# A hybrid attention block on eight cores: the own tokens' copy summed earlier on GpSimd, a front in six loads, a last projection in two column halves

### What is the reference?

```python
xn = rmsnorm(h, attn_norm_w[l])
proj = xn @ w_in[l]
hq, hf, hv, hg, cq, ckv, kr, kidx, widx, mq, gate_logits = jnp.split(proj, split_at, axis=-1)
o_a = hgrn2_mix(hq, hf, hv, lb_all[l])               # gated linear recurrence, 4 heads
o_b = dsa_mix(...)                                   # sparse attention: top 128 keys by an index score
o_c = mem_cross(mq, mem, mem_norm_w[l], w_mem_kv[l]) # attention over 256 memory rows
gates = jax.nn.sigmoid(gate_logits).reshape(B, T, N_BRANCH, D)
merged = (gates[:, :, 0] * (o_a @ w_br_hgrn[l]) + gates[:, :, 1] * (o_b @ w_br_dsa[l])
          + gates[:, :, 2] * (o_c @ w_br_mem[l]))
h = h + merged @ w_out[l]
m = rmsnorm(h, mlp_norm_w[l])
h = h + jnp.square(jax.nn.relu(m @ w_mlp_up[l])) @ w_mlp_down[l]
return rmsnorm(h, final_norm_w)
```

### What was edited?

Three parts. First, on GpSimd `xq` is summed after one remainder instead of two, and the inverse root of the tokens' mean squares comes before the second half of the second small unit's remainder is made, which moves behind it. Second, the front is six pieces of 512 KB instead of eight: weights' row blocks 0 to 3, tokens' 0 to 1, tokens' 2 to 3, weights' 4 to 7, tokens' 4 to 5, tokens' 6 to 7. Third, the last projection sums into two banks of 256 columns, a left and a right one, with matmuls of 256 columns. In its last group the four units are laid out anew, so that units 0 and 1 hold all the rows of the left columns and units 2 and 3 those of the right ones; the last unit is loaded by two DMAs of 512 KB, and TensorE starts on its first half alone. VectorE and ScalarE then work by column halves as well, the sum of squares has two parts that TensorE adds, and the last scaling is shared: the left half on VectorE, the right half on ScalarE.

```diff
-FRONT = (("w", 0, 2), ("x", 0, 1), ("x", 1, 2), ("w", 2, 4), ("x", 2, 4), ("w", 4, 8), ("x", 4, 6), ("x", 6, 8))
+FRONT = (("w", 0, 4), ("x", 0, 2), ("x", 2, 4), ("w", 4, 8), ("x", 4, 6), ("x", 6, 8))
...
+LAST = ("down", GROUPS - 1)
...
+    if name == "down":
+        return [(name, side) for side in SIDES] if at[0] == 0 else []
...
+            elif step == LAST and n == count // 2 - 1:
+                units.append((step, n, ("full", ("down", "left"))))
...
-                at = width // 2 if step == ("sm", 0, 0) else 0
+                at = width // 2 if step == ("sm", 0, 0) or n == len(UNITS) - 1 else 0
+                if n == len(UNITS) - 1:
+                    sp.dma_start(slots[s][:, 0:at], stream[n][:, 0:at]).then_inc(last_half_in, 16)
                 sp.dma_start(slots[s][:, at:width], stream[n][:, at:width]).then_inc(slot_in[s], 16)
...
             link(pool.memset(minus_half, -0.5))
-            split(2)
+            split(1)
             pool.wait_ge(x_lo_made, KT)
             pool.tensor_tensor(xq[:], x_hi[:, :, 0:Q].bitcast(f32), x_lo[:, :, 0:Q].bitcast(f32), ALU.add).then_inc(xq_made, 1)
             split(1)
             taken(pool, ("ms",))
             rsqrt(x_rs, x_ms).then_inc(x_rstd, 1)
-            split(2)
+            split(3)
...
-                    packed(step, ("down",), lambda kk, g=g: of_rows(uT[:, g, :], kk), N, first=g * KT, total=GROUPS * KT)
+                    hw = N // 2
+                    for n in range(UNITS_OF["down"]):
+                        if step == LAST:
+                            right, k0 = n // 2, n % 2 * 4
+                            key = ("down", SIDES[right])
+                            for kk in range(4):
+                                if n == UNITS_OF["down"] - 1 and kk < 2:
+                                    pe.wait_ge(last_half_in, 16)
+                                    w = slots[slot_of[FIRST[step] + n]]
+                                else:
+                                    w = weights(step, n)
+                                for side in range(2):
+                                    ws = (kk * 2 + side) * hw
+                                    last = pe.matmul(bank_of(key)[side * Q:(side + 1) * Q, 0:hw], of_rows(uT[:, g, :], k0 + kk),
+                                                     w[:, ws:ws + hw], start=False, stop=k0 + kk == KT - 1)
+                        else:
+                            w = weights(step, n)
+                            for kk in range(2):
+                                for right, key in enumerate(("down", side) for side in SIDES):
+                                    for side in range(2):
...
-            act.wait_ge(y_ready, 1)
-            act.activation(gated[:], h1[:], ACT.Square, scale=D ** -0.5, accum_out=y_ss).then_inc(y_squared, 1)
+            for right, side in enumerate(SIDES):
+                cs = slice(right * N // 2, (right + 1) * N // 2)
+                taken(act, ("down", side))
+                act.activation(gated[:, cs], h1[:, cs], ACT.Square, scale=D ** -0.5,
+                               accum_out=y_ss[:, right:right + 1]).then_inc(y_squared, 1)
+            act.wait_ge(y_rstd, 1)
+            act.wait_ge(weighed, 1)
+            act.activation(res[:, N // 2:N], res[:, N // 2:N], ACT.Copy, scale=y_rs).then_inc(res_ready, 1)
...
-            full(dve, ("down",))
-            take(dve.scalar_tensor_tensor(h1[:], bank_of(("down",))[:], h_r2, h1[:], ALU.mult, ALU.add), ("down",))
-            taken(dve, ("down",))
-            dve.memset(newton[:, 0:1], 0.0).then_inc(y_ready, 1)
             dve.wait_ge(final_in, 16)
-            link(dve.tensor_tensor(res[:], h1[:], final_row[:], ALU.mult))
+            for right, side in enumerate(SIDES):
+                key, cs = ("down", side), slice(right * N // 2, (right + 1) * N // 2)
+                full(dve, key)
+                take(dve.scalar_tensor_tensor(h1[:, cs], bank_of(key)[:, 0:N // 2], h_r2, h1[:, cs], ALU.mult, ALU.add), key)
+                taken(dve, key)
+                last = dve.tensor_tensor(res[:, cs], h1[:, cs], final_row[:, cs], ALU.mult)
+                if not right:
+                    link(last)
+            last.then_inc(weighed, 1)
```

More of the change, by code:

```diff
@@ L112, in banks_of @@
         return [("qir",), ("qn",)]
-    if name in ("pv", "down"):
+    if name == "pv":
         return [(name,)] if at[0] == 0 else []
+    if name == "down":
+        return [(name, side) for side in SIDES] if at[0] == 0 else []
     return [step]
@@ L149, in last_bank @@
     if name == "down":
-        return ("down",) if at[0] == GROUPS - 1 else None
+        return ("down", "right") if at[0] == GROUPS - 1 else None
     if name in SPREAD_OVER_TWO:
@@ L381, in hybrid_block @@
     h_ss, h_ms, h_r2 = stats(1), stats(1), stats(1)
-    y_ss, y_ms, y_rs = stats(1), stats(1), stats(1)
+    y_ss, y_ms, y_rs = stats(2), stats(1), stats(1)
     def own(h):
@@ L429, in hybrid_block @@
             sem("merged_ready"), sem("h_squared"))
-        y_ready, y_squared, y_mean, y_rstd, res_ready, stored = (
-            sem("y_ready"), sem("y_squared"), sem("y_mean"), sem("y_rstd"), sem("res_ready"), sem("stored"))
+        weighed, y_squared, y_mean, y_rstd, res_ready, stored = (
+            sem("weighed"), sem("y_squared"), sem("y_mean"), sem("y_rstd"), sem("res_ready"), sem("stored"))
         def full(e, key):
@@ L522, in _ @@
                 load(n)
-            sp.wait_ge(res_ready, 1)
+            sp.wait_ge(res_ready, 2)
             sp.dma_start(out, res[:]).then_inc(stored, 16)
@@ L964, in _ @@
                            ahead={} if at[0] else {1: lambda: h1_half(1)})
-                elif name in ("hss", "yss"):
-                    pe.wait_ge(h_squared if name == "hss" else y_squared, 1)
+                elif name == "hss":
+                    pe.wait_ge(h_squared, 1)
                     free(step)
-                    filled(pe.matmul(bank_of(step)[:, 0:1], fold, h_ss if name == "hss" else y_ss, start=True, stop=True),
-                           step)
+                    filled(pe.matmul(bank_of(step)[:, 0:1], fold, h_ss, start=True, stop=True), step)
+                elif name == "yss":
+                    free(step)
+                    for right in range(2):
+                        pe.wait_ge(y_squared, right + 1)
+                        last = pe.matmul(bank_of(step)[:, 0:1], fold, y_ss[:, right:right + 1], start=not right, stop=right == 1)
+                    filled(last, step)
                 elif name == "uT":
@@ L977, in _ @@
                     if g == 0:
-                        free(("down",))
-                    packed(step, ("down",), lambda kk, g=g: of_rows(uT[:, g, :], kk), N, first=g * KT, total=GROUPS * KT)
+                        for side in SIDES:
+                            free(("down", side))
+                    hw = N // 2
[18 more added lines that the diff above has]
+                                    for side in range(2):
+                                        ws = (kk * 2 + side) * N + right * hw
+                                        last = pe.matmul(bank_of(key)[side * Q:(side + 1) * Q, 0:hw],
+                                                         of_rows(uT[:, g, :], 2 * n + kk), w[:, ws:ws + hw],
+                                                         start=g == 0 and n == 0 and kk == 0, stop=False)
+                        done_with(last, step, n)
         @block.scalar
@@ L1479, in _ @@
             dve.wait_ge(y_rstd, 1)
-            dve.tensor_scalar(res[:], res[:], y_rs, None, ALU.mult).then_inc(res_ready, 1)
+            dve.tensor_scalar(res[:, 0:N // 2], res[:, 0:N // 2], y_rs, None, ALU.mult).then_inc(res_ready, 1)
 def shape_constants(core):
@@ L1568, in weight_units @@
             made[step] = by_rows_of_halves(up[:, n * D:(n + 1) * D])
+        elif step == LAST:
+            turned = down[n * D:(n + 1) * D].reshape(KT, P, D)[list(ROWS_OF_HALVES)].reshape(2, 4, P, 2, 2, N // 2)
+            made[step] = [turned[k0, :, :, :, right].transpose(1, 0, 2, 3).reshape(P, UNIT)
+                          for right in range(2) for k0 in range(2)]
         elif name == "down":
```

4 lines of the change are left out of this document (2 added, 2 removed).

### What did one profiled run look like?

How to read it: one execution, slowest core, us unless ns; L and a number is a source line. 1 busy time by engine, 2 the same in 40 slices (tenths; PEclk the granted TensorE clock), 3 DMA queues, 4 the chain that set the end, 5 groups by cost and what they waited for, 6 DMA issues and landing times.

```text
span 273.8 us, 3343 instructions; the slowest of 8 cores (267.5 to 273.8 us)
## 1 busy us (share of the span) xinstructions
PE 237.1 (87%) x1317; PEld 137.5 (50%) x1317; DVE 113.5 (41%) x217; ACT 87.1 (32%) x163; POOL 61.6 (23%) x48
## 2 busy tenths in 40 slices
PE   0599549999999999999799999899999999965571
PEld 0378416767455646765789664655533333311120
DVE  1378300228699999998961014813100000000003
ACT  3387140652853830618044304621101011000001
POOL 0003083930681490030365720000000000000000
PEclk9999968999999999999999999999999999999998
DMA  5999999998999989479099999999999999999950
GB/s 111 273 353 298 339 330 323 327 314 300 287 294 336 294 273 306 186 266 336 17 294 300 324 333 328 354 333 332 341 350 340 332 352 330 317 308 356 328 230 38
DMA packets 13343, 80.66 MB, mean 295 GB/s; under 512 B 1616, under 2 KB 1936, under 8 KB 4624
## 3 DMA queue, kind: packets, MB, share of 16 engines
q1 hardware_dynamic: 13328, 80.45, 89.6%
HBM read 80.18 MB, written 0.26 MB: 294 GB/s over the span
## 4 chain that ended last, share of the span: by engine, by line
issue 42%; DVE 23%; PE 19%; DMA 8%; SPq 4%; POOL 2%; ACT 1%; POOLq 0%
DMA slot<-in_stream 8%; PE bank L649 5%; DVE work L1350 4%; DVE stat L1349 4%; PE bank L630 4%; PE bank L632 4%; PE bank L631 4%; DVE b L1329 2%; SPq L492 2%; DVE mn_lo L1376 2%; DVE lev L1363 2%; POOL w_lo L544 2%; DVE A L1383 1%; DVE bo L1328 1%; PE bank L679 1%
## 5 line engine op out<-in xcount | busy, mean ns | idle before, releaser
L544 POOL TENSOR_TENSOR w_lo<-slot,w_hi 128x1024 fp32r<-128x1024 f32 (+1 forms) x17 | 41.0, 2419 | 71.0 <-ACT w_hi L1006 71.0
L649 PE MATMUL bank<-slot,xq 128*64 128x512 f32 (+1 forms) x160 | 35.9, 591 | 6.9 <-POOL xq L562 6.9
L649 PE MATMUL bank<-slot,uT 128*64 128x512 f32 x128 | 30.1, 601 | 10.3 <-DMA slot<-in_stream 10.3
L548 POOL TENSOR_TENSOR stat<-stat 128x2 f32<-128x2 f32 (+3 forms) x5 | 5.6, 1112 | 118.6 <-DVE stat L1478 110.9
L649 PE MATMUL bank<-slot,hT 128*64 128x512 f32 x128 | 28.5, 595 | 0.0
L1006 ACT ACTIVATE w_hi<-slot 128x1024 fp32r<-128x1024 f32 (+1 forms) x18 | 18.4, 1043 | 27.6 <-PE bank L632 15.3
L1472 DVE SCALAR_TENSOR_TENSOR h<-bank,stat,h 128x512 f32<-128x512 f32 x1 | 0.8, 750 | 63.4 <-PE bank L649 63.4
L649 PEld LDWEIGHTS bank<-slot,uT 128*64 128x64 f32 x128 | 8.3, 136 | 30.7 <-DMA slot<-in_stream 15.5
L649 PEld LDWEIGHTS bank<-slot,xq 128*64 128x64 f32 x160 | 11.1, 144 | 24.6 <-issue 16.1
L630 PE MATMUL bank<-w_hi,x_hi 128*128 128x512 f32 (+2 forms) x64 | 22.9, 359 | 0.0
L630 PE MATMUL bank<-x_hi,w_hi 128*128 128x512 f32 x32 | 14.2, 442 | 9.8 <-DVE x_lo L1223 9.7
(11 more groups left out here) (260 smaller groups left out, 383.5 us busy)
## 6 DMA issues: line engine op xcount, KB each, us to landing
slot<-in_stream SPq DMA_DIRECT2D x67, 1024.0 KB, 17.6
xr<-in_x SPq DMA_DIRECT2D x3, 512.0 KB, 10.2
slot<-in_stream SPq DMA_DIRECT2D x2, 640.0 KB, 24.9
memr<-in_mem SPq DMA_DIRECT2D x1, 1024.0 KB, 27.1
slot<-in_stream SPq DMA_DIRECT2D x2, 488.0 KB, 11.9
slot<-in_stream SPq DMA_DIRECT2D x1, 976.0 KB, 21.3
slot<-in_stream SPq DMA_DIRECT2D x2, 256.0 KB, 6.7
xr<-in_x SPq DMA_DIRECT2D x2, 256.0 KB, 7.8
```

The source lines that it names most:

```text
L544: pool.tensor_tensor(lo, whole, hi.bitcast(f32), ALU.subtract).then_inc(split_done, 1)
L548: return pool.tensor_tensor(rs, ms, minus_half[:, 0:rs.shape[-1]], ALU.pow)
L649: last = pe.matmul(bank_of(key)[side * Q:(side + 1) * Q, at:at + width], lhs(n * ks + kk), w[:, ws:ws + width], start=kx == 0, stop=kx == ...
```

### How fast was the old version?

| what | us |
|---|---|
| median of 3 runs | 273.12 (272.96 to 297.84) |
| the profiled execution: its own time | 275.88 |
| its span, slowest core (core 0), from the first instruction to the last | 273.8 |
| spans of the cores 0 to 7 | 273.8, 269.4, 267.5, 272.0, 271.8, 267.7, 269.8, 272.4 |
| busy: PE, DVE, ACT, POOL | 237.1, 113.5, 87.1, 61.6 |
| moved by DMA | 80.66 MB, 295 GB/s over the span |

### What was expected?

It took TensorE's wait for GpSimd's `xq`, with the low clock behind it, to delay VectorE's chain and the end. 273.12 less 6.3 (shift) and 1.7 (end) gave 265.1 us; 8-in-10 range 262.5 to 268.8.

### Did it help?

The kernel now needs 3.0% less time.

| | before | changed |
|---|---|---|
| median of 6 runs each | 273.76 us | 265.07 us (264.9 to 266.81) |
| ratio to before, 95% interval | | 0.9702 (0.9665 to 0.9739) |
| the same once more, another comparison | 275.26 us | 266.98 us; 0.9712 (0.9684 to 0.9739) |
| profiled execution; span of its slowest core | 275.88; 273.8 us | 265.1; 263.0 us |

The changed kernel is faster: 2.98% of 273.76 are 8.2 us. The two profiled executions stand 10.8 us apart, more than that, because the one shown of before lay 2.1 us above its median and the one of after at its median. In some executions of either kernel some cores show a lower granted clock and the time is some per cent longer (295.87 us in one of before, with 0.81 to 0.90 on four cores); ratios, intervals and differences are taken from the others.

What follows compares the result with a forecast made beforehand.

Steps and rivals of the forecast that it cites:

- the hole on `xq`: TensorE waits 6.9 us for GpSimd's `xq` before the gate parts; 16 matmuls behind it take 6.19 us, elsewhere 3.65.
- the shift: ("sm", 1, 1) on TensorE starts 6.3 us earlier, at 42.55 instead of 48.83; 8.4 us at most.
- the end: Work around and after the last unit's landing gets 1.7 us shorter, between 0.7 and 2.0; 0.95 from its split load.
- The front: Larger first pieces delay TensorE's first matmul to 13.6 and the end of ("sm", 0, 1) to 34.1: 3.05 us lost.
- What is late next: With `xq` early, the second small unit's second-half remainder, behind the inverse root, is ready at 42.35, just before ("sm", 1, 1).
- the bound of 36.64: With no loss in the front, the second small unit's arrival holds ("sm", 1, 0) until 36.64 us.
- Passing on in full: Time won before VectorE's first scan at 76 us reaches the end undiminished, since the DMA has 12.4 us idle.
- Rival B: Loads set the time, so the shift is absorbed and only the end's 1.7 us remain: 271.4 us; chance 0.10.
- D: Rival: the last unit's split load lands late, so the end gains nothing: 266.8 us; chance 0.04.
- A: Rival: the front's half clock lasts 9 busy us, not 5.2; shift 4.4 us, time 267.0 us; chance 0.18.
- C: Rival: full clock never comes before ("sm", 0, 1) is done; ("sm", 1, 1) 8.8 us later, time 280.2 us; chance 0.04.
- The offset: The profiled 275.88 us stood 2.76 us above the median, so the 8.0 us gain was subtracted from 273.12.

Runs made afterwards that it cites:

- e4: The changed kernel with the old front of eight pieces, run twice: ratios 0.9647 and 0.968 to the kernel before.
- e1: The kernel before with only GpSimd's new order, old front and old last projection: 268.18 us against 276.49, ratio 0.9735.
- e6: The changed kernel with GpSimd's inverse root back behind the whole remainder of the second small unit: 266.73 us, ratio 0.9662 to before.
- e3: The kernel before with only the last projection's column halves, old front and old order: ratio 0.9961 to before.
- e5: The changed kernel with its last unit loaded whole by one DMA: 267.54 us against 266.98 for the changed kernel; ratio 0.9728 to before.
- e7: The changed kernel with 14 matmuls on a constant tile ahead of TensorE's first real one: 266.7 us, ratio 0.9702 to before.

### Why the prediction came out right, step by step

The time (265.1 forecast, 265.07 measured) and the cause are right: the hole on `xq` was the price, its removal passed through, and the sum of 8.0 us stands against 8.2. But the sum is right by two errors that cancel in part: the shift was taken 1.0 to 1.5 us too small (6.3, where the runs show 7.3 to 7.75) and the end 0.5 to 0.6 too large. That the medians agree to 0.03 us is luck: the changed kernel's own median was 266.98 in another comparison, and the one of before, 273.12 where the forecast started, is 273.76 by all six runs.

- **The front** was the wrong term: a loss of 3.05 us, a first matmul at 13.6, the end of ("sm", 0, 1) at 34.1. On the slowest core the first matmul came at 11.91, and the gate parts began at 32.61. Two steps failed. The first is the landing of the first MB, 12.1: I read it on one of the two cores of before where the fourth piece came last (ScalarE takes it between 7.7 and 13.0 us, 10.0 on average). On the changed kernel's slowest core ScalarE takes the second piece, with which the first MB is there, at 10.35 (8.9 on average over the cores):

```profile
10.35 2.63 ACT L1057 ACTIVATE x_hi<-xr,col 128x512 fp32r<-128x512 f32 x4 [2.14 <-DMA xr<-in_x]
```

From there to the first matmul are 1.56 us, where I had 1.5. The direction was right (first matmul 2.2 us later than before on average, 0.9 to 1.0 later than in e4); the second mistake was to let that loss through to ("sm", 0, 1). I took "the rest is the same work" with only the 0.82 us wait in return. e4 shows what comes back: from the first matmul to the gate parts the cores take 21.4 and 21.6 us on average with eight pieces, and 20.1 and 20.5 with six. The edit costs nothing measurable, and I had its lower bound, no loss at all, in the range.

- **The shift** therefore is nearer to the 8.4 us that I gave as its maximum than to the 6.3 that I took: 7.75 us on the mean of the cores' first scans (74.30 to 66.55), 7.3 by the ratio of e1. It is made of a start of the gate parts 5.7 us earlier and 2.06 us of matmuls that no longer run behind a hole (5.71 on average before, 3.65 now). The rule that ("sm", 1, 1) starts 8.45 us after ("sm", 0, 1) ends held: 32.68 to 40.99 is 8.3.
- **What is late next** was named rightly in part. With the old front the arrival of the second small unit does hold ("sm", 1, 0) on some cores, as the bound of 36.64 said; e1's 35.52 is that case. The step that I watched, the root and the second half, costs nothing (e6).
- **Passing on in full**: no wait of TensorE on a DMA up to 230 us, and the slack before 140 us is still there. Rival B fell with e1: the first scans come 7.1 us earlier on average there, and the ratio gives 7.3. The two cores that I read for it do not show it, as the one that begins the scan 3.16 us earlier comes to its last unit 6.2 us earlier, twice as much.
- **The end** was too large: 1.7 us, against 1.1 by e3, or 0.56 for the halves and 0.65 for the rest by e5. I had 0.95 and 0.73. The 0.95 was not there to be had: TensorE waits only 0.50 us in front of its last unit, and its own matmuls stay, so a start without a wait wins no more than that on this core. From the last landing to the end of the last scaling I expected 3.9 us; the two cores that still wait for the second half show 4.06 (core 5) and 4.07 (core 7) from there to the store's issue. The last scaling gave nothing where I had 0.1; of the square and the residual the rows show 0.21 and 0.27 for my 0.2 and 0.33.
- **D** turned on the two halves of the last load. The Trainium skill (page "DMA: Bandwidth & Descriptors", section Bandwidth) advises transfers of at least 1 MiB; here the pair of 512 KB was not slower than the whole, with 0.56 us in its favour by medians whose intervals overlap.
- **Rivals A and C** did not come. Matmuls of the front fall from 0.63 to 0.40 us between 16.77 and 17.47, some 5.3 us behind the first one at 11.91 (2.7 to 5.7 us on the 16 cores of the two traces); the prediction had 5.2 busy us at half clock, A 9. And the gate parts run in 3.65 us on all eight cores, so the clock was up by then everywhere.
- **The offset**: I subtracted the sum from the median and not from the profiled 275.88, and that was needed, as that execution was not a typical one.

Open: by the point values the front is worth between 1.5 us of loss and 0.7 of gain, which these intervals do not settle. From the first scan to the store the mean over cores is 193.8 us before, and between 191.1 and 192.8 in the nine executions with the new end and its halves. The old end with the new order (e1) stands at 192.7, and e5, with the new end but its last unit whole, at 193.8 as before. The end explains some 1.2 of the difference; the rest is as large as the scatter between executions, and its cause stays open. No version tried beats the changed kernel by more than the intervals.

### What carries over to other kernels?

When an in-order engine holds a cheap result that another waits for, look at what it queues in front of it: an instruction whose input is still on its way makes everything behind it wait for that arrival, and moving 1.3 us of work ahead of it was worth 7 us here, 2 of them as clock. Where work follows arrivals, an earlier first instruction need not bring its end forward: with eight pieces the first matmul came 0.9 to 1.0 us earlier and the gate parts no earlier, as what was won came back as further waits. And look at every core before saying that an experiment did what it was built for: the clock that e7 was to raise stayed up on one core of eight. Price a change against the median, and check over all cores whether the core that the profile picked had an unlucky start.

### What did the runs show of the hardware?

The sum of the own tokens takes 1.26 us on GpSimd in before and 1.73 in the changed kernel, the same instruction on the same data. By stretch, in the changed kernel (behind the length of the stretch the third group of numbers is VectorE's busy time):

```profile
24.80:26.60 1.80, 1.80 (x11) 1.52 (x10) 1.70 (x2) 0.00 (x0) 1.77 (x2) 1.00 1.04 334
```

and in the kernel before:

```profile
36.60:37.90 1.30, 0.00 (x0) 0.00 (x0) 0.00 (x0) 0.00 (x0) 1.30 (x3) 0.50 0.96 323
```

VectorE is busy for 1.70 of 1.80 us beside it now, and for none before. The Trainium skill ("GPSIMD Engine Reference", section 1. Specifications) says that the two engines contend for SBUF when VectorE reads two inputs from there, as its sums of squares do; the trace agrees, at 0.47 us here. TensorE, which is busy beside it as well, is not the cause: a remainder takes 2.24 us beside an idle TensorE and 2.25 beside a busy one. It costs nothing, as `xq` is six us early.

Twice as many matmuls of half the columns take no longer: 16 of 256 columns span 1.95 us (e5), 8 of 512 columns 1.94.

A wait of 0.96 us was followed by a stretch at a granted clock of 0.66 (e1, core 0); on core 7 of e7 a wait of 1.03 us at the same place was not (1.00 from 36 to 46 us).

The profile's clock alone does not show the slow start of a front: on core 6 of the changed kernel it reads 1.00 from 12 to 16 us, where matmuls of 512 columns span 0.63 us. In e7 (core 3) matmuls of this span stand under a clock of 0.50, so the half clock of the front is read from the spans.
